# One reciprocal that writes the spread tile in place of a reciprocal and a copy, in the three pair attentions of a two-block transformer

## The edit

In both `dve_norm` the reciprocal reads the two sums through the broadcast view that the copy had read the inverses through, and writes `over` itself. The copy is dropped, and with it the wait of the copy for the reciprocal (`link`, a semaphore of DVE's own). The small row of inverses (`st[:, 3, both]`) is no longer written for these pairs. Nothing is moved: DVE has 128 instructions fewer, and all else stands in the same order on each engine. Below the first function, the lines of the kernel after are one lower, below the second two.

```diff
@@ PairAttention.dve_norm
-        link(nc.vector.reciprocal(st[:, 3, both], st[:, 2, both]))
-        nc.vector.tensor_copy(self.over[u % 2][:].rearrange("p (i n) -> p i n", i=2),
-                              st[:, 3, both].unsqueeze(2).broadcast_to([P, 2, 64])).then_inc(self.inverse, 1)
+        nc.vector.reciprocal(self.over[u % 2][:].rearrange("p (i n) -> p i n", i=2),
+                             st[:, 2, both].unsqueeze(2).broadcast_to([P, 2, 64])).then_inc(self.inverse, 1)
@@ HeadPairs.dve_norm
-        self.link(V.reciprocal(self.stat[:, 3, both], self.stat[:, 2, both]))
-        V.tensor_copy(self.over[u % 2].rearrange("p (i n) -> p i n", i=2),
-                      self.stat[:, 3, both].unsqueeze(2).broadcast_to([P, 2, 64])).then_inc(self.inverse, 1)
+        V.reciprocal(self.over[u % 2].rearrange("p (i n) -> p i n", i=2),
+                     self.stat[:, 2, both].unsqueeze(2).broadcast_to([P, 2, 64])).then_inc(self.inverse, 1)
```

## The program it belongs to

```
# layer 0, sparse heads (8 heads)        # layer 1 (16 heads)
p = jax.nn.softmax(s, axis=-1)           p = jax.nn.softmax(s, axis=-1)
o = einsum('bhqk,bqkd->bqhd', p, v_sel)  o = einsum('bhqk,bkhd->bqhd', p, v)
# then (mix * silu(gate)) @ w_o          # then (o * silu(gate)) @ w_o

# window attention (8 heads), with a sink
m = jnp.maximum(jnp.max(logits, axis=-1, keepdims=True), sink_l)
p = jnp.exp(logits - m)
denom = jnp.sum(p, axis=-1, keepdims=True) + jnp.exp(sink_l - m)
o = einsum('bkrqj,bjkd->bqkrd', p / denom, vb)
```

## Baseline

| | |
|---|---|
| Time, median of 3 runs | 2412.17 us (2411.51 to 2412.3) |
| Profiled execution, span from first to last instruction | 2412.2 us |
| Profiled execution, time of its own | none is given beside the span; the span equals the median |
| Mean granted TensorE clock | 0.982 |
| PE busy | 2293.1 us, 95% |
| DVE busy | 1721.1 us, 71% |
| ACT busy | 1338.0 us, 55% |
| POOL busy | 653.4 us, 27% |
| Layer 0's attention | about 406 to 755 us of the span |
| Layer 1's attention | about 975 to 1345 us |
| Window attention | about 1582 to 1785 us |

### Its profile

The page is one execution under the profiler, slowest core; times in us unless marked ns, Lnnn a source line. Parts: engine busy times, 40 slices in busy tenths (PEclk is TensorE's granted clock), DMA queues, the critical chain, the costliest instruction groups (busy, mean ns, idle before and its releaser), DMA issues. The chain is left out here.

```text
span 2412.2 us, 36011 instructions
## 1 busy us (share of the span) xinstructions
PE 2293.1 (95%) x13399; PEld 1787.5 (74%) x13399; DVE 1721.1 (71%) x3317; ACT 1338.0 (55%) x2172; POOL 653.4 (27%) x576
## 2 busy tenths in 40 slices
PE   9999999899999999999998999989967999999998
PEld 7687887555656987777777889767746888888886
DVE  4899995677774225666677456477766988889887
ACT  5646212455555375555655443455554777777774
POOL 2446211011010000766677600002223112212211
PEclk9999999999999999999999999999978999999999
DMA  4121214011013332233333431121146999999996
GB/s 159 35 80 62 80 51 135 31 53 49 32 47 105 86 75 64 75 85 83 85 117 96 143 136 58 42 96 54 36 171 272 389 383 383 392 392 382 383 397 194
DMA packets 163110, 361.09 MB, mean 150 GB/s; under 512 B 34944, under 2 KB 82768, under 8 KB 162940
## 3 DMA queue, kind: packets, MB, share of 16 engines
q1 hardware_dynamic: 149564, 312.49, 35.8%
q0 software_dynamic: 13232, 46.25, 6.9%
q10 hardware_dynamic: 144, 0.07, 0.0%
HBM read 325.16 MB, written 38.86 MB: 151 GB/s over the span
## 5 line engine op out<-in xcount | busy, mean ns | idle before, releaser
L1344 ACT ACTIVATE a_pT<-ps 128x512 f32<-128x512 f32 (+3 forms) x176 | 79.5, 484 | 164.3 <-PE ps L1213 162.9
L4249 POOL DMA_INDIRECT out_dram<-m_q,e_token x15 | 35.7, 2383 | 443.9 <-DVE m_q L4452 443.9
L1356 ACT ACTIVATE a_p<-ps,a_stat 128x384 f32<-128x384 f32 (+7 forms) x192 | 129.1, 674 | 21.4 <-DVE a_stat L1440 15.3
L3150 ACT ACTIVATE l_lat<-ps,h_stat 128x384 f32<-128x384 f32 (+7 forms) x128 | 94.2, 741 | 78.1 <-DVE h_stat L3351 40.5
L2723 POOL TENSOR_TENSOR ada_acc<-ada_acc,ada_w 128x384 f32<-128x384 f32 x112 | 117.5, 1049 | 8.8
L1260 PE MATMUL ps<-l_wo,a_mixT 128*128 128x512 f32 x256 | 119.6, 593 | 0.0
L3160 ACT ACTIVATE h_pT<-ps 128x512 f32<-128x512 f32 (+2 forms) x192 | 83.5, 490 | 56.0 <-PE ps L3030 56.0
L4071 DVE TENSOR_TENSOR x_w2l<-x_raw,x_w2h 128x4096 fp32r<-128x4096 f32 x23 | 101.8, 4425 | 17.9 <-ACT x_w2h L4063 17.9
L4071 DVE TENSOR_TENSOR x_w1l<-x_raw,x_w1h 128x4096 fp32r<-128x4096 f32 x23 | 101.8, 4425 | 16.0 <-ACT x_w1h L4063 16.0
L4063 ACT ACTIVATE x_w2h<-x_raw 128x4096 fp32r<-128x4096 f32 x24 | 87.2, 3635 | 42.0 <-PE ps L4286 36.1
L4071 DVE TENSOR_TENSOR x_w0l<-x_raw,x_w0h 128x4096 fp32r<-128x4096 f32 x23 | 101.8, 4424 | 8.3 <-ACT x_w0h L4063 8.0
(11 more groups left out here) (778 smaller groups left out, 7149.4 us busy)
## 6 DMA issues: line engine op xcount, KB each, us to landing
x_raw<-in_w_gate SPq DMA_DIRECT2D x25, 2048.0 KB, 11.3
x_raw<-in_w_down SPq DMA_DIRECT2D x24, 2048.0 KB, 10.3
x_raw<-in_w_up SPq DMA_DIRECT2D x23, 2048.0 KB, 12.0
ada_w<-in_w_ada POOLq DMA_DIRECT2D x64, 384.0 KB, 3.7
m_ufT<-in_w_up SPq DMA_DIRECT2D x9, 2048.0 KB, 11.8
m_ufT<-in_w_down SPq DMA_DIRECT2D x8, 2048.0 KB, 13.3
l_raw<-in_e_w_in SPq DMA_DIRECT2D x28, 512.0 KB, 3.7
m_ufT<-in_w_gate SPq DMA_DIRECT2D x7, 2048.0 KB, 10.3
```

Of the source, the lines that this page charges most:

```text
L1356: nc.scalar.activation(self.p[2 * (u % 2) + side][:, 0:pair.width], self.S(u, side)[:, 0:pair.width], ACT.Exp, bias=self.stat[:, 1, s], sc ...
L3150: self.nc.scalar.activation(p[:, 0:w].rearrange("p (i n) -> p i n", i=2) if w > 512 else p[:, 0:w], self.S(u, side), ACT.Exp, bias=self.st ...
```

## On the chip

New time over old: 1.0018, so close to no change.

The changed kernel takes 2416.83 us in the median of 19 runs (2414.27 to 2421.29), the kernel before 2412.95 us beside it (19 runs). The ratio is 1.0018, with a 95% interval of 1.0012 to 1.0024: a small loss, of 3.9 us by the medians, and 4.8 us between the two profiled executions (spans 2417.0 and 2412.2). The forecast was 2416.8.

What follows compares the result with a forecast made beforehand. PE was taken as the bound, busy 95% of the span, with DVE mattering only where PE waits for it. 1.05 + 0.76 + 1.05 + 1.7 = 4.6 us on 2412.2 gave 2416.8 us, range 2412.8 to 2423.0.

Steps and rivals of the forecast that it cites:

- Price of a spread: Each of 128 spreads on DVE: reciprocal 957 ns, step 0.87 us in place of 0.34, so +0.53 us.
- Layer 0: First block, PE's wait at 424.16: two spreads ahead of the exponential come through whole, +1.05 us.
- Layer 1: PE's waits for exponentials: +0.76 us from the third and sixth head pairs, +1.05 us from the last.
- third head pair: Layer 1: L3342, shifted past POOL's hold, ends 0.38 us later; the sixth pair alike, together +0.76 us.
- the five pairs that were to give nothing: Layer 1: L3342 ends together with a POOL instruction that holds it, so a start 0.53 later adds nothing.
- last head pair: Layer 1, narrow steps: two spreads shift POOL's start and the end of its hold of L3342, +1.05 us.
- Window: Window attention from 1591.71: three spreads with DVE without a pause, 1.6 us plus some 0.1, +1.7 us.
- The step that failed: Window attention: after the stretch's +1.7 us, DVE has idle times of about one microsecond again.
- The held copies: Window, near 1749: reciprocal not held by POOL, L1612 held instead, PE's 1.20 us wait stays; counted as nothing.
- the prediction's signs of being wrong: Line under 0.5 or over 1.2 us, PE's 1752 wait shorter, or layer 1's L3150 waits up over 4 us.
- The other signs: DVE's idle time for PE falls by some 50 us; PE's L3150 waits growing over 4 us would refute.
- how thick the cover is: Most steps: DVE idles for PE, 0.74 us at 429.48, more than 0.53, so the longer reciprocal is hidden.

Runs made afterwards that it cites:

- changed again: The changed kernel run once more with no edit; 1.0022 (1.0013 to 1.0031) against the kernel before, 2418.24 us.
- layer 0 alone: The kernel before with the new one-reciprocal spread only in layer 0's 32 spreads; ratio to before 1.0003 (0.9993 to 1.0014).
- +1.1 alone: The kernel before with the new spread only in layer 1's 64 spreads; ratio to before 0.9996 (0.9987 to 1.0004).
- Doubling the suspected cost: The changed kernel with every spread's reciprocal written twice into the same tile; 1.0171 (1.0155 to 1.0186), 2453.1 us.

## Review

### Why the prediction held, point by point

**Price of a spread.** 957 ns forecast, 952 measured; step 0.87 us, forecast and measured. What it adds to DVE's row is less than the +0.53 of the forecast, 0.44 to 0.47 us, as the instruction right behind the old copy had been longer (0.34 and 0.28 us in layer 0's first block) than it is behind the reciprocal (0.25 and 0.23), which the forecast left out. The reciprocal's outputs cost 6.2 ns each, (952 - 202) / 120. The Trainium skill (VectorE: DVE Perf Modes, section "First, the fixed hardware budget") gives the reciprocal a repeat count of 8; the prediction's estimate from it, 8.3 ns, is too high here, and the rows decided rightly.

**Layer 0.** +1.05 forecast, +0.91 measured at the wait of PE, twice 0.44 to 0.47, and the same in three more profiles (0.91, 0.91, 0.83). Not foreseen: a stretch at half speed right behind it, 0.54 of full clock from 428 to 434 where before had 0.81. It cost 1.4 us at 432, in all three profiles with the new spread in this place (changed, changed again, layer 0 alone), and none of three others without it lost time there. In before a like stretch followed near 438 that the changed kernel did not have, so the stage ended at +1.0 as forecast, partly by luck; in the second profile of the changed kernel it ended at +2.9, in layer 0 alone at +2.2.

**Layer 1.** +1.9 forecast; +3.0 in the first profile, +1.3 in the second, +1.1 alone. The 3.0 hold 1.2 us of a half-speed stretch near 1321: products of 128x512 take 0.63 us there in place of 0.39, and from 1318 to 1328 the granted clock is 0.83 after and 1.00 before. The rest splits otherwise than forecast. In the third head pair L3341 (L3342 before) ended clear of POOL, as expected; timeline of DVE, POOL and PE, kernel after:

```profile
1073.95 1.01 POOL L2722 TENSOR_TENSOR ada_acc<-ada_acc,ada_w 128x384 f32<-128x384 f32 x1
...
1075.18 0.17 DVE L3341 TENSOR_SCALAR h_stat<-h_stat 128x2 f32<-128x2 f32 x1
...
1075.26 1.89 DVE L3310 TENSOR_TENSOR h_turn<-l_raw,h_turn 128x256 f32<-128x256 f32 x2
...
1076.89 0.41 PE L3014 MATMUL ps<-h_K0h,h_Q0h 64*128 64x320 f32 x2 [0.78 <-ACT l_lat L3149]
```

PE's wait ends 0.94 later than in before (1075.95), of which 0.57 had been there: +0.37, forecast 0.38. The sixth pair gave +0.38, and both came so in four profiles; the five pairs that were to give nothing gave 0.00 to 0.05 here. But L3310 behind it, with both inputs in SBUF, fell across POOL's next work and took 1.89 us where it had taken 0.74, which added 0.5 us. In other head pairs the change won: the fifth pair's copy at 1165.46 had taken 1.08 us beside POOL, and with the reciprocal in its place the shift fell by 0.4. In the second pair L3311 had taken 2.21 us and its successor takes 1.54, and the shift fell by 0.45; it fell so in "only layer 0" too, where layer 1 was untouched, so this hangs on the phase against POOL. These draws nearly cancel: up to 1290 us the stage cost 0.4 to 0.8 in the four profiles with the new spread, 0.76 forecast. The last head pair cost 0.5 to 1.0 of the forecast 1.05 until 1307, but -0.5 to 2.4 in four profiles in which nothing was changed in this stage, so its term is not shown.

**Window.** +1.7 forecast, +1.4 measured ahead of the split products: 0.47 for each of three spreads in place of 0.53. The step that failed is that nothing more would come. Of PE's three waits the first was longer than in before, 1.36 us in place of 0.73; the other two were shorter, 0.57 and 0.46 in place of 1.10 and 1.09, as PE was at half clock from 1600.9 us on. The twelve products then cost 2.15 us of clock, more than the delay itself. Why the clock fell here is open: the pauses of before between 1600 and 1605 us were not shorter, and its clock stayed full. Of the loss 2.2 us came back up to 1900 us: 0.8 in the window's later steps, which I counted at nothing, and 1.5 behind them, in the products ahead of the experts above all, where PE's clock had been low in before for longer. These 1.5 us are not the change's: the unchanged kernel gives 2.2 back in the same place.

**The held copies.** Forecast: the reciprocal is not held by POOL, and L1612 is held in its place. Timeline of the kernel after, then the line's times:

```profile
1755.55 0.95 DVE L1462 RECIPROCAL a_over<-a_stat 128x128 f32<-128x128 f32 x1
1755.58 2.35 POOL L3934 TENSOR_TENSOR m_q<-m_q,w_xb 128x1024 f32<-128x1024 f32 x1
1756.41 2.06 DVE L1611 TENSOR_TENSOR w_mixl<-a_mixT,w_mixh 128x512 fp32r<-128x512 f32 x1
...
1758.62 0.47 PE L1598 MATMUL ps<-w_woh,w_mixh 128*128 128x512 f32 x1 [1.06 <-DVE w_mixl L1611]
```

```profile
L1611 DVE TENSOR_TENSOR w_mixl<-a_mixT,w_mixh x8: 679/2064/2071, 1614.7 to 1774.6; 128x512 fp32r<-128x512 f32 x8
```

The subtraction's median went from 0.68 (duration in the earlier trace rows) to 2.06 us, and none of the 128 reciprocals ran over 955 ns. The hold moved one instruction down, as forecast. The Trainium skill (SBUF — State Buffer, section "Who interferes with whom") has it so for an instruction with two inputs in SBUF, and the 2.06 us beside POOL's 2.35 us agree. But it is worth a little more than the nothing that I counted: PE's wait of 1.20 us became 1.06, and in each of six blocks the shift falls by 0.13 us at this place, which is the 0.8 that came back. A shorter wait at 1752 was one of the prediction's signs of being wrong; here its term of nothing missed 0.8 us.

**The other signs.** DVE's idle time for PE fell by 34 us (341.5 to 307.6), not by some 50, and PE's waits for the exponentials of layer 1 grew by 0.2 us, far under 4.

**The total.** 4.6 forecast; 3.9 by the medians, 2.9 to 5.8 by the interval. What the traces show of DVE's own delay is 0.9 in layer 0, 0.4 to 0.8 in layer 1 and 1.4 in the window, so 2.7 to 3.1 us; the last head pair is not shown. The clock is a second term, which the prediction lacked: 1.4 to 2.2 us in the window's split products, each time, and 1.4 us behind layer 0's first wait, which was given back in one of three profiles. A third, the 0.8 us gained behind the held subtraction, takes part of it away. So the price and the places were right and the closeness of the sum is partly luck. That 2416.83 us were measured with 2416.8 forecast is luck altogether, as the forecast stood on the 2412.17 us of three runs, and the kernel before took 2412.95 beside the changed one. Beyond these terms a stage in which nothing was changed moves by up to 4 us in either direction from one execution to the next, where the granted clock differs. Why the clock falls where it does is open, as no run set it. The profiled span is also some 1.8 us shorter than the time of the same execution wherever both are on record (2417.0 and 2418.77 here), so that the span of before equals its median says nothing of how that execution compares with the others.

### What to carry to other kernels

Price a widened operation by the slope between two widths that the trace already has, and charge it only where the work behind it on its engine is waited for: 128 times 0.53 us came to 4 us of 68. Measure such a price to the instruction after next, as the one right behind can change its length too. Doubling the suspected cost shows how thick the cover is, and here the second helping, 109 us of DVE, cost nine times the first of 43. Where a stage's shift in one pair of profiles is about a microsecond, look at the granted clock of both, and at a second profile of the same program, before giving it to the change; a step of a few microseconds' length that recurs with the change, and is nil without it, says more than the stage.

### What the runs showed of the hardware beyond this

PE's products of 128x512 took 0.63 us at a granted clock of 0.50, 0.39 at 1.00. The half-speed stretches of layer 0's first block came behind pauses of PE (of 0.79 us up to 424 and 3.25 up to 436 in before), but not every pause was followed by one: before had 1.10, 0.63 and 1.09 us of them between 1599 and 1605 and was at full clock from 1604 to 1614. Two profiles of one program differed by 5.7 us, 3.7 of them before 390 us, in the stage before any of this. A reciprocal costs 6.2 ns a column at 128 columns, so one that spreads costs some 0.47 us more of DVE's row than a small one and a copy; it isn't held by POOL's work, where the copy was for up to 2.27 us.
